# Input projections of four layers: a third pair of tiles by seven block products, and added transposes in the first stage

## What was changed

In `begin_stage`, TensorE transposes the unit matrix into an unused bank 24 times after the third chunk's columns and 24 times after the fourth's, and of the eight scale-and-shift operations of each half one of 256 columns goes from ScalarE to VectorE: ScalarE has three, VectorE five. In `layer_in_stage` the third pair of the first chunk is made by seven products in all four layers. Its weight sums are made by GpSimd in two halves, the first at the stage's beginning, the second while pair 1 is projected, into a place of their own, since the plain pairs still need the weights as they are. VectorE makes the token sums of pair 2 first, then those of pairs 0 and 1. The rotation table's landing place moves from `z_s` to a part of `q_t` or `v_s`.

```diff
--- before.py
+++ after.py
@@ -449,6 +449,13 @@
                 pe.wait_ge(*copied.at(c + 1))
                 mod_columns(pe, sums(c), rows[:, c % 2, :], pick).then_inc(*turned.tick())
 
+            def keep_busy(times):
+
+                pe.wait_ge(*moved_a.at(NT - 1))
+                pe.wait_ge(*moved_v.at(NT - 1))
+                for x in range(times):
+                    pe.transpose(pr.bank(0)[:, P * (x % 4):P * (x % 4) + P], pr.eye[:, :], pr.eye[:, :])
+
             for i in range(3):
                 flip(i)
             row_sums(0)
@@ -460,8 +467,10 @@
             row_sums(2)
             columns(1)
             columns(2)
+            keep_busy(24)
             row_sums(3)
             columns(3)
+            keep_busy(24)
 
         @block.scalar
         def _(act):
@@ -501,6 +510,8 @@
                     act.wait_ge(*moved_v.at(NT))
                 for f in (4 * h + 2, 4 * h + 3):
                     for v, cols in enumerate((slice(0, SEQ), slice(SEQ, TOK))):
+                        if v and f == 4 * h + 2:
+                            continue
                         act.activation(out_t[:, f, cols], out_t[:, f, cols], ACT.Identity,
                                        scale=pr.norm_scale[:, f, v:v + 1], bias=pr.modulation[:, f, v:v + 1])
 
@@ -551,8 +562,10 @@
                     dve.wait_ge(*moved_v.at(NT))
                 else:
                     dve.wait_ge(*moved_a.at(NT))
-                for f in (4 * h, 4 * h + 1):
+                for f in (4 * h, 4 * h + 1, 4 * h + 2):
                     for v, cols in enumerate((slice(0, SEQ), slice(SEQ, TOK))):
+                        if v == 0 and f == 4 * h + 2:
+                            continue
                         dve.tensor_scalar(out_t[:, f, cols], out_t[:, f, cols], pr.norm_scale[:, f, v:v + 1],
                                           pr.modulation[:, f, v:v + 1], ALU.mult, ALU.add)
 
@@ -605,9 +618,10 @@
     turns = [i for i, u in enumerate(units) if u[1] in ("q", "k", "kv")]
     turn_no = {u: i for i, u in enumerate(turns)}
     pairs = [(units[2 * g][0], units[2 * g][3] // 2) for g in range(n // 2)]
-    plain = sum(c == 0 for c, _ in pairs)
+    plain = 2
     n_chunks = len(chunk_kinds)
     in_chunk = [sum(c == x for c, _ in pairs) for x in range(n_chunks)]
+    left_order = [*range(plain, NT // 2), *range(plain)]
     HALF, KH = WCOLS // 2, KT // 2
 
     (g_loaded, tables, projected, squared, summed, rooted, normed, crossed, rotated, turned, moved,
@@ -615,11 +629,12 @@
          "gains_loaded", "pj_tables", "pj_projected", "pj_squared", "pj_summed", "pj_rooted", "pj_normed",
          "pj_crossed", "pj_rotated", "pj_turned", "pj_moved", "pj_v_copied", "pj_z_gated", "pj_z_read", "pj_chained",
          "pj_pool_chained"))
-    averaged = pr.counter("norm_chained")
+    averaged, first_summed = pr.counter("norm_chained"), pr.counter("st_first")
     (rope_loaded, products, p1_out, u2_out, u4_out, u3_out, left_summed, right_summed) = (pr.counter(s) for s in (
         "pj_rope_loaded", "st_products", "st_p1_out", "st_u2_out", "st_u4_out", "st_u3_out", "st_left", "st_right"))
-    rope_at = 0 if n_chunks % 2 else WCOLS
-    rope_t = z_s[:, 0:2, rope_at:rope_at + NT * 64].rearrange("p s (t f) -> p s t f", t=NT)
+    rope_home = q_t if kind == "A" else v_s
+    rope_t = rope_home[:, 0:2, 0:NT * 64].rearrange("p s (t f) -> p s t f", t=NT)
+    first_home = (q_t if kind == "A" else k_t)[:, 2:4, 0:WCOLS]
     flat = pr.X[:, :, :].rearrange("p t n -> p (t n)")
     w_next = pr.weights.next - 1
     with pr.stage() as (block, local):
@@ -743,10 +758,15 @@
                 lo, hi = 2 * g, 2 * g + 1
                 b11, b21 = halves(w[:, 0:KH, 0:HALF]), halves(w[:, KH:KT, 0:HALF])
                 t1, b22 = halves(w[:, 0:KH, HALF:WCOLS]), halves(w[:, KH:KT, HALF:WCOLS])
+                if c == 0:
+                    t1 = [first_home[:, ks, :].rearrange("p (k n) -> p k n", k=2) for ks in range(2)]
                 s1, s2, s3, s4 = a_block(p, 1, 0), left[:, p, 0], left[:, p, 1], left[:, p, 2]
                 product(part_of(lo, 0), a_block(p, 0, 0), b11)
-                pe.wait_ge(*left_summed.at(4 * p + 4))
-                pe.wait_ge(*right_summed.at(8 * c))
+                pe.wait_ge(*left_summed.at(4 * left_order.index(p) + 4))
+                if c:
+                    pe.wait_ge(*right_summed.at(8 * c))
+                else:
+                    pe.wait_ge(*first_summed.at(8))
                 product(part_of(hi, 1), s2, sums_of(c, 0))
                 pe.wait_ge(*p1_out.at(x + 1))
                 product(part_of(lo, 1), s1, t1)
@@ -923,7 +943,7 @@
                 b11, b12 = w[:, ks, 0:HALF], w[:, ks, HALF:WCOLS]
                 b21, b22 = w[:, hs, 0:HALF], w[:, hs, HALF:WCOLS]
                 t2, t3, t4 = (right(c, x, piece // 4) for x in range(3))
-                if c >= 3 and piece == 0:
+                if c >= 2 and piece == 0:
                     pool.wait_ge(*products.at(7 * (sum(in_chunk[:c - 1]) - plain)))
                 if c == n_chunks - 1 and piece == 0:
                     pool.wait_ge(*pr.counter("x_aside").now())
@@ -941,7 +961,25 @@
                     last = pool.tensor_tensor(t4, b21, t2, ALU.subtract)
                 last.then_inc(*right_summed.tick())
 
+            def first_sums(ks):
+
+
+
+                w = pr.weights.get(pool, w_next)
+                lo, hi = slice(2 * ks, 2 * ks + 2), slice(KH + 2 * ks, KH + 2 * ks + 2)
+                b11, b12 = w[:, lo, 0:HALF], w[:, lo, HALF:WCOLS]
+                b21, b22 = w[:, hi, 0:HALF], w[:, hi, HALF:WCOLS]
+                t1 = first_home[:, ks, :].rearrange("p (k n) -> p k n", k=2)
+                t2, t3, t4 = (right(0, x, ks) for x in range(3))
+                pool.tensor_tensor(t1, b12, b11, ALU.subtract).then_inc(*first_summed.tick())
+                pool.tensor_tensor(t3, b22, b12, ALU.subtract).then_inc(*first_summed.tick())
+                pool.wait_ge(*first_summed.at(4 * ks + 1))
+                pool.tensor_tensor(t2, b22, t1, ALU.subtract).then_inc(*first_summed.tick())
+                pool.wait_ge(*first_summed.at(4 * ks + 3))
+                pool.tensor_tensor(t4, b21, t2, ALU.subtract).then_inc(*first_summed.tick())
+
             piece = 0
+            first_sums(0)
             for g in range(len(pairs) + 1):
                 both = [i for i in (2 * g - 2, 2 * g - 1) if i in turn_no]
                 if both:
@@ -952,7 +990,9 @@
                 if rope:
                     for i in both:
                         cross_of(i)
-                if g == plain:
+                if g == 1:
+                    first_sums(1)
+                if g == in_chunk[0]:
                     table_of(table_order[1])
                 if g < len(pairs):
                     c = pairs[g][0]
@@ -1068,15 +1108,17 @@
 
 
                 a11, a12, a21, a22 = a_block(p, 0, 0), a_block(p, 0, 1), a_block(p, 1, 0), a_block(p, 1, 1)
-                if p == 0:
+                done = 4 * left_order.index(p)
+                if done == 0:
                     dve.wait_ge(*pr.counter("x_aside").now())
-                wait_projected(dve, min(2 * p + 2, 2 * plain))
+                if p < plain:
+                    wait_projected(dve, 2 * p + 2)
                 dve.tensor_tensor(left[:, p, 1], a11, a21, ALU.subtract).then_inc(*left_summed.tick())
-                dve.wait_ge(*left_summed.at(4 * p + 1))
+                dve.wait_ge(*left_summed.at(done + 1))
                 dve.tensor_tensor(a21, a21, a22, ALU.add).then_inc(*left_summed.tick())
-                dve.wait_ge(*left_summed.at(4 * p + 2))
+                dve.wait_ge(*left_summed.at(done + 2))
                 dve.tensor_tensor(left[:, p, 0], a21, a11, ALU.subtract).then_inc(*left_summed.tick())
-                dve.wait_ge(*left_summed.at(4 * p + 3))
+                dve.wait_ge(*left_summed.at(done + 3))
                 dve.tensor_tensor(left[:, p, 2], a12, left[:, p, 0], ALU.subtract).then_inc(*left_summed.tick())
 
             def early_sum(x):
@@ -1134,7 +1176,7 @@
                 if not parts or g < len(pairs):
                     gates_of(done)
                 if 1 <= g <= 3:
-                    left_sums(g - 1)
+                    left_sums(left_order[g - 1])
                 if plain <= g < len(pairs):
                     late_sums(g - plain)
             if parts:
```

## The computation

```python
# rotation and RMS norms per head of q and k, f32 throughout; four layers of kinds A, B, C, A
for i in range(DEPTH_2):
    kind, j = i % N_MIXERS, i // N_MIXERS
    need_ctx = i < DEPTH_2 - 1
    sh, sc, gt = jnp.split(jax.nn.silu(c) @ ada_w[i] + ada_b[i], 3, axis=-1)
    shc, scc, gtc = jnp.split(jax.nn.silu(c_ctx) @ ada_w[i] + ada_b[i], 3, axis=-1)
    h = rms_norm_2(x, norm_g[i]) * (1.0 + sc[:, None]) + sh[:, None]
    hc = rms_norm_2(xc, norm_g[i]) * (1.0 + scc) + shc
    w_in = (a_w_in, b_w_in, c_w_in)[kind][j]
    u, z = jnp.split(h @ w_in, [n_mix_cols], axis=-1)
...
# mixer_a and mixer_c (mixer_b has the norms, but no rotation)
q = rms_norm_2(q.reshape(b, n, A_KV_HEADS, A_GROUP, HEAD_DIM), q_g)
k = rms_norm_2(k.reshape(b, n, A_KV_HEADS, HEAD_DIM), k_g)
q, k = axial_rope(q, ang), axial_rope(k, ang)
```

## Where the time went without the edit

| what | value |
|---|---|
| time, median of 3 runs | 2803.73 us (2802.19 to 2805.55) |
| the profiled execution: time, span | 2809.7 us, 2807.9 us |
| TensorE matmul busy | 2698.8 us, 96% |
| VectorE busy | 1697.6 us, 60% |
| ScalarE busy | 956.4 us, 34% |
| GpSimd busy | 832.8 us, 30% |
| granted TensorE clock, mean | 0.99 |

### Profiler output for the unedited kernel

How to read it: one execution, slowest core, us unless ns; L and a number is a source line. 1 busy time by engine, 2 the same in 40 slices (tenths; PEclk the granted TensorE clock), 3 DMA queues, 4 the chain that set the end, 5 groups by cost and what they waited for, 6 DMA issues and landing times. The chain is left out here.

```text
span 2807.9 us, 57631 instructions
## 1 busy us (share of the span) xinstructions
PE 2698.8 (96%) x23748; PEld 2130.7 (76%) x23748; DVE 1697.6 (60%) x3048; ACT 956.4 (34%) x2219; POOL 832.8 (30%) x1067
## 2 busy tenths in 40 slices
PE   6999999999999999999999999999999899999998
PEld 4978788785755887767688867777888676868886
DVE  4657767764426846564753257659833776475665
ACT  2012323224422226642221248321212675222661
POOL 3323243240014510012323115236531444254000
PEclk8999999999999999999999999999999999999999
DMA  6230100101432113302011161131011311212100
GB/s 237 96 128 21 43 19 3 49 28 69 151 113 82 49 42 136 108 15 105 32 61 60 60 222 30 52 112 61 31 61 61 135 61 61 87 58 88 76 2 31
DMA packets 108422, 205.88 MB, mean 73 GB/s; under 512 B 21923, under 2 KB 26162, under 8 KB 107648
## 3 DMA queue, kind: packets, MB, share of 16 engines
q1 hardware_dynamic: 107888, 201.30, 20.5%
q0 software_dynamic: 272, 0.89, 0.1%
HBM read 186.85 MB, written 15.54 MB: 72 GB/s over the span
## 5 line engine op out<-in xcount | busy, mean ns | idle before, releaser
L726 PE MATMUL psum<-weights,h_t 128*128 128x256 f32 x1488 | 355.3, 382 | 5.5 <-ACT early_work L815 5.5
L726 PEld LDWEIGHTS psum<-weights,h_t 128*128 128x128 f32 x1488 | 280.7, 191 | 45.3 <-ACT early_work L815 6.7
L1529 DVE TENSOR_REDUCE neg_max<-psum 128x1 f32<-128x768 f32 x160 | 152.2, 953 | 70.0 <-PE psum L1329 47.4
L726 PE MATMUL psum<-z_l,x_tiles 128*128 128x256 f32 x816 | 192.8, 379 | 0.5 <-POOL z_l L941 0.5
L726 PEld LDWEIGHTS psum<-z_l,x_tiles 128*128 128x128 f32 x816 | 155.0, 190 | 21.9 <-issue 0.9
L826 ACT ACTIVATE early_work<-psum 128x512 f32<-128x512 f32 (+1 forms) x80 | 45.0, 565 | 365.5 <-DVE psum L1099 249.6
L1099 DVE TENSOR_TENSOR psum<-psum,early_work 128x512 f32<-128x512 f32 x62 | 43.1, 695 | 144.4 <-PE psum L726 144.4
L1601 POOL TENSOR_TENSOR z_l<-z_l,inv_total 128x128 f32<-128x128 f32 x64 | 25.6, 401 | 347.1 <-DVE inv_total L1541 291.2
L1464 ACT ACTIVATE prob<-psum,neg_max 128x768 f32<-128x768 f32 x128 | 115.7, 904 | 14.1 <-DVE neg_max L1529 9.2
L726 PE MATMUL psum<-weights,x_tiles 128*128 128x256 f32 x496 | 117.2, 379 | 0.0
L1486 ACT ACTIVATE early_work<-psum 128x512 f32<-128x512 f32 x136 | 81.5, 599 | 96.4 <-PE psum L1364 96.4
(11 more groups left out here) (524 smaller groups left out, 6462.6 us busy)
## 6 DMA issues: line engine op xcount, KB each, us to landing
weights<-in_ada_w_dram SPq DMA_DIRECT2D x30, 2048.0 KB, 8.1
weights<-in_a_w_in_dram SPq DMA_DIRECT2D x10, 2048.0 KB, 8.2
weights<-in_b_w_in_dram SPq DMA_DIRECT2D x8, 2048.0 KB, 7.9
weights<-in_c_w_in_dram SPq DMA_DIRECT2D x8, 2048.0 KB, 7.9
weights<-in_w_in_dram SPq DMA_DIRECT2D x6, 2048.0 KB, 8.1
x_aside<-x_tiles SPq DMA_DIRECT2D x24, 512.0 KB, 2.7
x_tiles<-x_aside SPq DMA_DIRECT2D x4, 3072.0 KB, 15.3
weights<-in_a_w_out_dram SPq DMA_DIRECT2D x4, 2048.0 KB, 8.1
```

The lines of the kernel that those rows point to most:

```text
L726: last = pe.matmul(dst, lhs[:, k, :], rhs[k // 2][:, k % 2, :], start=k == 0, stop=k == KH - 1)
L1529: last = dve.tensor_reduce(neg_max[:, i % 4, m:m + 1], score(i, m, 0, keys), AX, ALU.max, negate=True)
```

## On the chip

The kernel now needs 0.56% more time.

| | before | after |
|---|---|---|
| median | 2803.36 us (2802.19 to 2805.55, 4 runs) | 2819.51 us (2816.2 to 2822.6, 4 runs) |
| profiled execution: time, span | 2809.7, 2807.9 us | 2816.2, 2814.4 us |
| DVE, POOL busy | 1697.6, 832.8 us | 1711.6, 879.4 us |
| PE busy | 2698.8 us | 2694.1 us |

The kernel got slower by 16.2 us: ratio 1.0056, 95% interval 1.0044 to 1.0068. The two profiled spans differ by only 6.5 us. That is the draw of two executions: stretches of the recurrent stages, which the change doesn't touch, had a lower granted clock in the profiled execution of before (one of 37.0 us at 0.86, which after had in 31.9 us at 1.00). So the account goes by stages, by the start of the same DMA issue in both traces.

What follows compares the result with a forecast made beforehand. TensorE was taken to bound the kernel (96% busy), but not everywhere the change acts. Layers 0, 2 and 3 add 14 us, layer 1 saves 1.5, the start 5.5: plus 7 us, 2810 us, range 2801 to 2817.

Steps and rivals of the forecast that it cites:

- Direction and place: Whole kernel slower by plus 7 us, VectorE and GpSimd late in layers 0, 2 and 3; chance of slower 0.50.
- the new waits in the layers: TensorE waiting for late VectorE and GpSimd: 5 to 6 us in layers 0 and 3, 7 to 8 in layer 2.
- By layers: Net input-stage change: plus 4 us in layers 0 and 3, plus 6 in layer 2, minus 1.5 in layer 1.
- The first stage: Kernel start: transposes fill gaps; fourth row sum and columns save about 2.6 us, next products half of 6.0; about 5.5 gained.
- VectorE's five further sums: In the input stages VectorE gets five more sums, about 2.6 us.
- The saving of 1.8 us in each layer: Four input stages: a pair of 13.90 us becomes seven products of 12.1, 1.8 less each, 7 in all without waits.
- The way to the other side: Both engines catch up in later pairs' slack; 1 us of each layer's waits stays; near 2796 us; chance of faster 0.13.

Runs made afterwards that it cites:

- the second one with GpSimd's sums alone: Changed kernel with pair 2 plain and GpSimd's eight unused weight sums per layer; only the DMA loading the next weights waits for them: 2810.08 us, ratio 1.0023.

## Looking back

### Why the prediction was wrong

The main cause of the measured 16.2 us: GpSimd's eight additional weight sums in each input stage. Without them, and all else changed, the kernel took 2803.38 us instead of 2819.51. They make VectorE late, the engine that already set the pace at the head of the three input stages with rotation. VectorE's first four sums of the tokens in a stage, which are now those that the seven products of the changed pair (pair 2, the third of the first chunk) need, took 1.75 and three times 0.69 us in layer 0 before and take 1.75 and three times 1.64 us while GpSimd works, and the same in layer 3; in layer 2 only one sum more is slowed, but VectorE waits 2.46 us for the mean squares that GpSimd makes behind the weight sums. TensorE waits over 4 us in pair 2 of layers 0, 2 and 3. That the eight operations are the cause is shown by leaving them out; how the cost parts into slower sums and late means is read from the traces, and no run changed one without the other.

The layers are compared below by one stretch of each input stage, from the issue of its load of gains to the next issue of a load of the weights that follow.

- *Direction and place.* The forecast of a slower kernel, by VectorE and GpSimd being late in the layers with rotation, was right; the size was not: plus 7 us and at most 2817 were forecast, plus 16.2 and 2819.51 came.
- *The step that failed: the new waits in the layers.* The prediction put the end of pair 2's token sums where the trace of before had the last token sum of pair 0 (at 886.7 us, 1.6 us after TensorE would need it). That row was of sums that ran mostly with GpSimd idle. With GpSimd's operations added the four take 6.8 us instead of 3.9, and the wait is 4.3 us instead of 1.6, in layer 0 as in layer 3. The prediction had counted the additional operations as time in GpSimd's own queue, ahead of the mean, and as nothing for VectorE's speed.
- *The clock after the wait was missing from the sum.* After 4.3 us without work TensorE's granted clock was 0.58 for 6 us, close to the lower of its two levels (1.2 of 2.4 GHz), and two products of pair 2 cost 5.97 us instead of 3.46: 2.5 us in layer 0. The Trainium skill, "TensorE: Matmul & The Clock Gate", Part 1, says that the array falls to half rate when it has had too little to do; the trace agrees, with products at 3.57 us instead of 1.73.
- *By layers.* Forecast: plus 4 in layers 0 and 3, plus 6 in layer 2, minus 1.5 in layer 1, together 12.5. Measured: 6.1, 5.6, 5.7 and plus 0.6, together 18.0. Layer 2 was right, with some luck in the size, since the clock had no term. Its mechanism was right too: TensorE's fourth product there starts when VectorE's first sum of the pair's products (the early sum) is ready, which stands behind the late mean. In layer 1 the prediction expected nearly the whole saving, but TensorE waited 1.76 and 0.42 us for two of VectorE's sums that stood behind the late mean, more than the shorter pair saved.
- *The first stage.* Forecast: minus 5.5. In the profiled execution the fourth row sum fell from 3.64 to 1.92 us, its columns from 1.87 to 1.05 and the next stage's products from 16.87 to 13.97, 5.4 together and as forecast, but the third row sum took 1.6 us more at the lower clock, and the next load came only 4.2 us earlier. With this part alone the kernel took 2798.41 us, about 4.5 under the kernel before (ratio 0.9988, 0.9976 to 1.0001). The mechanism held; the size was about a microsecond too high.
- *VectorE's five further sums* were put at 2.6 us a layer and are real: leaving them and ScalarE's copy of the first product out, in a kernel already without weight sums and token sums for the pair, gave 6.8 us in the four stretches.
- *The saving of 1.8 us in each layer* was taken as sure and only the waits as uncertain. It is 1.65 us: the 13.90 us of the plain pair is a duration in the trace, and from the pair's first start to that of what follows it cost 13.74, the seven products 12.09. And it isn't there in three of the layers: with the pair's seven products made without any sum to make or to wait for, the four stretches were only 2.5 us shorter than before, not 7, and 1.5 of it in layer 1. Where VectorE sets the pace, a shorter pair turns into a wait.
- *The way to the other side*, that VectorE and GpSimd catch up in later pairs, did not come: in layer 0 the pair after pair 2 began 5.3 us later than before, counted from the stage's beginning, the next 5.6, and the stretch ended 6.1 later.

Of the 16.2 us the stages of the two profiled executions account for 13.8 (18.0 - 4.2); that the rest is the spread of executions is argued from the granted clocks, not shown.

### What to carry to other kernels

Before work goes to an idle engine, look at what its neighbour does in the same microseconds: here GpSimd had time to spare, but VectorE's sums of 128x512 with both inputs in SBUF took 2.4 times as long beside it (1.64 instead of 0.69 us). A duration read from a row is that of its neighbourhood: when the change fills the neighbour's queue, take the duration from a row where it was full (the trace of before had such rows, 1.64 us for the same sum in layer 2). Look as well at what stands behind the new work in its own queue (in layer 2 the mean, for which VectorE waited 2.46 us). And a product form that saves TensorE 1.65 us of 13.7 is worth that only where TensorE sets the pace; at the head of a stage, where the other engines have just begun, another engine may.

### What was not expected of the hardware

Transposes of the unit matrix in the gaps kept TensorE's clock: the granted clock was 1.00 from 32.2 to 44.6 us, where it had been 0.55. But the clock's fall is not the same in each execution. In the profiled execution of after it fell already in the gap of 1.69 us before the third row sum, which then took 3.52 instead of 1.92 us, after gaps of nearly the same length that had passed without a fall (1.66 us in before's, 1.82 in that of the first stage's part alone).

Eight kernels with the same first stage were profiled once each. In six the next load of weights was issued 4.2 to 5.7 us earlier than before. In the other two, the one without token and weight sums for pair 2 and the second one with GpSimd's sums alone, it came only 0.9 and 1.2 us earlier: the clock had fallen before the transposes and stayed low through the first 24 of them (granted 0.50 from 32.2 to 36.0 us), which took 4.9 and 5.4 us instead of 2.8. So the transposes keep a full clock from falling in a gap, but an execution in which it is low when they begin gains little from them.
